# Feed-forward of a hybrid decoder layer: the ring of gate and up weight chunks, from three buffers to five

## The diff under test

The ring has five buffers; the waits and the semaphores follow its length. The two more buffers take 8 KB of each partition, in space that the attention's tensors have left.

```diff
+NRING = 5
-    ring += [sb(f"ring{i}", [128, 8, 256], BF16) for i in (1, 2)]
+    ring += [sb(f"ring{i}", [128, 8, 256], BF16) for i in range(1, NRING)]
-    w_g = [sem(f"w_g{i}") for i in range(3)]
+    w_g = [sem(f"w_g{i}") for i in range(NRING)]
 (TensorE)
-                rg = n % 3
+                rg = n % NRING
-                e.wait_ge(w_g[rg], 16 * (n // 3 + 1))
+                e.wait_ge(w_g[rg], 16 * (n // NRING + 1))
 (GpSimd)
-            if n >= 3:
-                e.wait_ge(p_u, n - 2)
-            e.dma_start(out=ring[n % 3][:], in_=wgu_d[n % NFC].rearrange("p (c j) -> p c j", j=256)).then_inc(w_g[n % 3], 16)
+            if n >= NRING:
+                e.wait_ge(p_u, n - NRING + 1)
+            e.dma_start(out=ring[n % NRING][:],
+                        in_=wgu_d[n % NFC].rearrange("p (c j) -> p c j", j=256)).then_inc(w_g[n % NRING], 16)
```

## The computation

```python
D_MODEL, SEQ, D_FF = 1024, 4096, 2816
x = x + jnp.einsum('bse,ed->bsd', mixed, w_out[l])
h = _rmsnorm(x, ffn_norm_w[l])
g = jnp.einsum('bsd,df->bsf', h, w_gate[l])
u = jnp.einsum('bsd,df->bsf', h, w_up[l])
x = x + jnp.einsum('bsf,fd->bsd', jax.nn.silu(g) * u, w_down[l])
```

## Baseline

| | |
|---|---|
| median of 3 runs | 2948.24 us (2943.89 to 2952.01) |
| the profiled execution, its own time | 2951.38 us |
| its span (slowest core; cores 2926.1 to 2949.6) | 2949.6 us |
| PE / DVE / ACT / POOL busy | 82% / 62% / 56% / 12% |
| mean granted TensorE clock, by core | 0.958 to 0.961 |
| chain that ended last, by engine | PE 52%, ACT 22%, issue 10%, DMA 10%, DVE 5% |
| of that, DMA ring<-wgu | 9% |
| ring<-wgu loads | 176 of 512 KB |

### Profiler output for the unedited kernel

How to read it: one execution, slowest core, us unless ns; L and a number is a source line. 1 busy time by engine, 2 the same in 40 slices (tenths; PEclk the granted TensorE clock), 3 DMA queues, 4 the chain that set the end, 5 groups by cost and what they waited for, 6 DMA issues and landing times.

```text
span 2949.6 us, 45252 instructions; the slowest of 8 cores (2926.1 to 2949.6 us)
## 1 busy us (share of the span) xinstructions
PE 2421.2 (82%) x13872; PEld 976.6 (33%) x13872; DVE 1833.1 (62%) x3233; ACT 1643.6 (56%) x1865; POOL 342.0 (12%) x428
## 2 busy tenths in 40 slices
PE   5679788887777777777766667998999998999999
PEld 2333333342222222222211113343434343434344
DVE  6868687767999999999999994322231313131311
ACT  5565757556999999999979993111111111111110
POOL 2211111100000000000030000302121212121200
PEclk8899898998999999999988998999999999999999
DMA  7321111101000000000080004747465656465553
GB/s 208 107 55 40 44 42 42 31 10 23 5 1 1 12 1 1 1 1 1 1 157 1 1 1 71 144 89 133 97 124 105 117 107 115 101 121 114 108 105 81
DMA packets 66758, 185.89 MB, mean 63 GB/s; under 512 B 6112, under 2 KB 18400, under 8 KB 66528
## 3 DMA queue, kind: packets, MB, share of 16 engines
q0 software_dynamic: 39200, 110.64, 22.3%
q1 hardware_dynamic: 27328, 72.37, 7.6%
HBM read 268.44 MB, written 20.97 MB: 98 GB/s over the span
## 4 chain that ended last, share of the span: by engine, by line
PE 52%; ACT 22%; issue 10%; DMA 10%; DVE 5%; ACTq 0%; SPq 0%; DVEq 0%; POOLq 0%; POOL 0%
ACT E L666 13%; PE pz L572 10%; DMA ring<-wgu 9%; PE po L305 5%; PE pz L418 4%; PE po L459 4%; PE pc L553 3%; PE po L553 3%; PE pc L558 3%; PE pz L524 3%; PE po L558 3%; PE pz L341 3%; PE po L317 2%; ACT expS L672 2%; ACT expS L642 1%
## 5 line engine op out<-in xcount | busy, mean ns | idle before, releaser
L666 ACT ACTIVATE E<-pz 128x2048 bf16<-128x2048 f32 (+1 forms) x288 | 519.4, 1804 | 12.6 <-PE po L459 6.2
L418 PE MATMUL pz<-qk 64*128 64x512 bf16 (+1 forms) x1152 | 175.9, 380 | 180.9 <-ACT E L666 179.4
L672 ACT ACTIVATE expS<-expS 128x1024 bf16<-128x1024 bf16 (+1 forms) x288 | 298.7, 1037 | 15.6 <-DVE expS L881 15.4
L572 PE MATMUL pz<-Wd,actT 128*128 128x512 bf16 x1408 | 306.3, 379 | 1.1 <-DVE actT L956 1.1
L642 ACT ACTIVATE expS<-pz 128x768 bf16<-128x768 f32 (+1 forms) x192 | 178.5, 931 | 193.4 <-PE pz L341 193.0
L440 PE MATMUL pc<-expS,sl 128*128 128x512 bf16 (+1 forms) x512 | 194.1, 379 | 87.5 <-ACT expS L672 86.7
L865 DVE TENSOR_SCALAR E<-E 128x1024 bf16<-128x1024 bf16 (+1 forms) x576 | 213.4, 412 | 52.6 <-ACT E L666 47.0
L956 DVE TENSOR_TENSOR actT<-pc,sg 128x512 bf16<-128x512 f32 x88 | 60.9, 692 | 286.1 <-PE pc L558 255.6
L956 DVE TENSOR_TENSOR actT<-po,sg 128x512 bf16<-128x512 f32 x88 | 60.9, 692 | 274.9 <-PE po L558 274.9
L1062 POOL DMA_DIRECT2D ring<-wgu x176 | 95.7, 544 | 1148.2 <-PE pc L558 607.7
L442 PE MATMUL pc<-expS,tri 128*128 128x512 bf16 (+1 forms) x576 | 214.3, 383 | 4.8 <-ACT expS L672 4.7
(11 more groups left out here) (117 smaller groups left out, 4084.8 us busy)
## 6 DMA issues: line engine op xcount, KB each, us to landing
ring<-wgu POOLq DMA_DIRECT2D x176, 512.0 KB, 6.7
xs<-x SPq DMA_DIRECT2D x32, 512.0 KB, 5.7
cs<-rope SPq DMA_DIRECT2D x32, 512.0 KB, 4.0
xf<-x SPq DMA_DIRECT2D x32, 512.0 KB, 5.4
out<-xf SPq DMA_DIRECT2D x32, 512.0 KB, 2.6
Wp<-w_pairs POOLq DMA_DIRECT2D x8, 768.0 KB, 9.1
Wd<-w_down POOLq DMA_DIRECT2D x2, 2816.0 KB, 38.9
oA_d<-oAt POOLq DMA_DIRECT2D x32, 128.0 KB, 2.1
```

Source lines behind the costliest of these rows:

```text
L418: ins = e.matmul(pz[:, b, h, q0:512], lhsT=qk[pi % 2][hs, 1, kb2(J, b)], rhs=qk[pi % 2][hs, 0, G * 512 + q0:(G + 1) * 512], start=True, st ...
L572: ins = e.matmul(banks[ny % 2], lhsT=actT[:, fc, blk(b4)], rhs=Wd[:, fc, ts(half)], start=(fc == 0), stop=(fc == NFC - 1))
L666: e.activation(out=E2[t % 5][:, :, :, q0:512], in_=pz[:, :, :, q0:512], func=AF.Exp).then_inc(a_E, 1)
L672: e.activation(out=L2[t % 3][:, :, q0:512], in_=L2[t % 3][:, :, q0:512], func=AF.Ln, bias=1.0, scale=1.0).then_inc(a_sp, 1)
```

## Measured

Run time went down by 2.3%.

The kernel with five buffers takes 0.9771 of the time before, 95% interval 0.9745 to 0.9797. From 2948.24 us that is 2880.7 us: 67.5 us less, with 59.8 to 75.2 us inside the interval. The new kernel's own times were 2884.55, 2885.82 and 2886.72 us, beside a before of 2943.89 to 2955.25 us. (The ratio is taken over undisturbed executions; the other three of its six, at 3083 to 3105 us, ran with a lower TensorE clock on one die, which executions of the kernel before show too, up to 3111 us, and they are left out.)

The account below looks back on a forecast made before the run. TensorE, stopped by late weight chunks in the feed-forward stage, was taken as the bound. Between 53 us saved if latency binds and about 40 us if the DMA rate does, it took 46: 2948 - 46 = 2902 us, range 2890 to 2926.

Parts of the forecast that it names:

- TensorE sets the pace and late chunks of weights stop it: Feed-forward stage, last 1,150 us or so: TensorE's waits for weight chunks not yet landed, 53.1 us in all.
- the lead of two chunks is too short for the landing: Ring loads, three buffers: 6.9 us less about half a microsecond, against landings of 5.0 to 9.1 us, median 6.7.
- the slow third: Ring loads with three buffers: the slowest third was claimed to land late; five buffers give 13.8 us.
- The gain, put at 46 us: Feed-forward stage: time expected to go with five buffers, 46 us, from 2948 to 2902 us.
- 53 us (all the listed waits, if latency is the bound): Gate and up matmuls: if latency was the bound, all 53 us of waits for weight chunks go.
- The 40 us for the case that the DMA rate is the bound: Down projection: only two more chunks per tile move there, 5.7 us each tile, about 40 us over seven tiles.
- the strongest rival: Feed-forward stage: TensorE without gaps granted about 4% less clock, leaving about 2948 us; only within 0.3% given, at 0.04.

## Afterwards

### Why the prediction had the direction and not the size

The kernel became 67.5 us faster (ratio 0.9771, interval 0.9745 to 0.9797), about 2881 us, where 2902 us was forecast with a range from 2890 to 2926. The main cause of the gain: with five buffers a ring load is issued four chunks (13.8 us) ahead instead of two (6.9 us), and no load lands later than that (the longest on any core took 11.9 us), so TensorE never waits for gate and up weights. Its waits for them, 43.5 to 56.4 us a core, went to none.

- **That TensorE sets the pace and late chunks of weights stop it: right.** After the change no other wait took their place, and the feed-forward stage shrank by 66.4 us in the mean of the cores, the whole span by 64.4 us.
- **That the lead of two chunks is too short for the landing: right,** though not as it was worked out. With a lead of about 6.4 us and a median landing of 6.7 us not the slow third but over half of the loads would be late; listed waits fell on 48 of 176 chunks, as a late chunk also gives the loads already issued behind it more time. With four buffers, a lead of three chunks, and nothing else changed, the kernel took 2890.62 and 2896.06 us. With five buffers of which only chunks 3 and 4 of a tile are loaded earlier, the ratio to before was 0.9989 (0.9955 to 1.0022).
- **The gain, put at 46 us as a middle between 53 us (all the listed waits, if latency is the bound) and 40 us (if the DMA rate is): the step that failed,** in both of its terms. Of the 21.5 us by which it fell short, 7 come from going below the 53 us, and the rest from the 53.1 us, which were taken as the most there was to gain. They were a lower bound: on the core where they were read, the slowest, the stage shrank by 69.2 us. Each listed wait is 0.16 us short, since a group of matmuls is drawn 1.89 us long where the next can follow at 1.73 us (7.7 us over 48 waits), and the waits cost clock as well (6.8 us on that core, 6.4 us in the mean of the eight).
- **The 40 us for the case that the DMA rate is the bound** came from multiplying the two more chunks per tile by their load time. With only these two loaded early and every other load as with three buffers, the time was 0.9989 of before, which can't be told from no gain (4.7 us in the stage's mean). With five buffers but these two loads held back, the time was 2911.40 us, so they are worth about 26 us on the slowest core and 19.4 us in the stage's mean beside a longer lead; a burst of three loads at once, which that kernel has and the full change has not, may be part of it. The rate counts as a limit on catching up, not as a price per chunk. At TensorE's pace the ring loads ask for 524 KB in 3.45 us, 152 GB/s, and one x load to every three chunks for 51 GB/s more: 202 GB/s (an estimate), as much as or more than the 191 to 201 GB/s that the full DMA engines carried after the change. A core that starts this part behind stays behind. In the last tile, which has no x loads, even the kernel with the two loads held back lost at most 0.8 us on any core.
- **That the granted clock could eat the gain, named as the strongest rival: it did not happen, and the sign was the other one.** The rival asked whether a busier TensorE is granted less. The trace before held the other effect: 27 stretches at half the clock on the eight cores, each beside a wait for weights of 1.97 us or more. After the change, and with four buffers, no core has one in the feed-forward after its first 30 us. The clock gave 6.4 us.
- **Not in the prediction: why a load was slow.** Of 68.0 us lost in the mean of the cores, 41.9 us fell at four chunks per tile whose loads were issued together with a load of x, the last of them with a load of the stored attention output as well. With three buffers and these loads moved into the down projection and the start of the next tile, those four lost 10.1 us, the kernel took 2920.79 us in its one execution that compares, and the stage's mean fell by 28.9 us. Moving the squares of GpSimd out of the same part changed nothing (2950.76 and 2953.62 us). So nearly half of the gain was to be had without any buffer.

Left open: whether it is the core's own DMA engines or the memory shared with another core that sets the 185 to 201 GB/s of the stretches in which the DMA engines are full. The ring loads read f32 and write bf16, and the rate counts what is written. In three stretches of 10 us in the gate and up part of the new kernel, at 191, 198 and 201 GB/s, GpSimd's queue, which carries the ring loads, moved 151, 147 and 125 GB/s, and SyncE's 37, 51 and 74. With the first counted twice that makes 325 to 345 GB/s of reads (an estimate from the trace's rates). The Trainium skill, "HBM Reference", Specifications (TRN2), gives about 358 GB/s for each core of a pair; the estimate lies a little below it, and no run here had one core load alone. That neighbours meet somewhere shows in the five-buffer kernel whose loads of chunks 3 and 4 were held back: of each two neighbouring cores one was 16 to 30 us slower than the other, in all 16 pairs of four executions. That they meet in the memory is not shown.

### What to carry to other kernels

A listed wait in front of pipelined matmuls is a lower bound of what it costs: compare start to start with an undisturbed stretch, and look for half-clock stretches behind it. For a ring of buffers, compare the lead (buffers less one, times the time of a chunk, less the issue) with the longest landing, not the median, and leave room, as the landing grows with the loads in flight (longest on the slowest core 9.1 us with three buffers, 12.0 with four, 11.7 with five); then ask which other transfers are issued at the same point, as moving those brought nearly half the gain here for no memory. What more buffers preload in an idle stretch paid here only together with a longer lead.

### What the runs showed of the hardware

- A 512 KB ring load (1 MB of f32 read) landed after 6.77 us with no x load beside it and after 8.02 us when an x load had been issued 0.46 us before; the median on the slowest core was 6.1 us with the x loads moved away, 6.7 us before, 8.0 with four buffers and 8.7 with five.
- Waits of 2 to 4.4 us in a busy stream came with lost clock: 27 stretches at 0.50 for 3.41 or 6.83 us, 1.7 to 10.2 us lost a core over the stage, in a stage whose mean granted clock reads 0.95 or more on every core in each 100 us from 1900 us on. With no wait over 1.6 us (four buffers) there was none.
- With the waits gone the stage takes the same time on all eight cores, 1019.3 to 1019.7 us, where it had taken 1078.3 to 1089.8 us.
